# Prompt attention: value products of two query tiles joined to 176 columns, the mask added on the score bank

**Profile.** The page is one execution under the profiler, slowest core; times in us unless marked ns, Lnnn a source line. Parts: engine busy times, 40 slices in busy tenths (PEclk is TensorE's granted clock), DMA queues, the critical chain, the costliest instruction groups (busy, mean ns, idle before and its releaser), DMA issues.

```text
span 2773.1 us, 58914 instructions
## 1 busy us (share of the span) xinstructions
PE 2686.1 (97%) x25059; PEld 2546.8 (92%) x25059; DVE 1931.1 (70%) x2366; ACT 1094.9 (39%) x1615; POOL 339.3 (12%) x357
## 2 busy tenths in 40 slices
PE   8999999999999898899999999999998999999998
PEld 8998988888899667799989999999998999999997
DVE  3374554554554386787987787788777888888887
ACT  3221221222221375445535555555553333333331
POOL 3011101111010131111102222222220000000000
PEclk9999999999999999999999999999999999999999
DMA  7889999999999862377536666666678757565732
GB/s 241 295 315 403 413 407 412 405 409 406 411 405 373 301 201 98 104 211 203 149 118 204 189 202 180 199 192 193 188 235 278 242 180 239 161 218 173 235 98 95
DMA packets 542216, 691.84 MB, mean 249 GB/s; under 512 B 25723, under 2 KB 467164, under 8 KB 531538
## 3 DMA queue, kind: packets, MB, share of 16 engines
q1 hardware_dynamic: 465042, 477.59, 52.2%
q0 software_dynamic: 13872, 141.28, 12.5%
q10 hardware_dynamic: 63040, 69.21, 7.3%
HBM read 589.21 MB, written 98.79 MB: 248 GB/s over the span
## 4 chain that ended last, share of the span: by engine, by line
PE 47%; DVE 1%; DMA 1%; SPq 1%; issue 0%; ACT 0%; DVEq 0%; ACTq 0%
PE big_G L2390 15%; PE big_G L2392 15%; PE big_G L2391 15%; DMA raw<-in_w_down 1%; PE big_G L2499 1%; SPq L2245 0%; DMA raw<-in_w_up 0%; PE big_G L2495 0%; PE big_G L2497 0%; PE big_G L2496 0%; DVE raw L2679 0%; DVE wl L2667 0%; DVE base L2679 0%; SPq L2261 0%; DVE big_xl L2687 0%
## 5 line engine op out<-in xcount | busy, mean ns | idle before, releaser
L472 PE MATMUL prj_G<-prj_xh,prj_wh 128*128 128x280 f32 (+1 forms) x1696 | 500.5, 295 | 1.7 <-issue 1.7
L474 PE MATMUL prj_G<-prj_xh,prj_wl 128*128 128x280 f32 (+1 forms) x1696 | 495.2, 292 | 0.0
L473 PE MATMUL prj_G<-prj_xl,prj_wh 128*128 128x280 f32 (+1 forms) x1696 | 494.2, 291 | 0.0
L727 DVE STREAM_TRANSPOSE prj_kT<-base 128x4096 f32<-128x4096 f32 x64 | 284.4, 4444 | 259.3 <-PE prj_S L505 259.3
L2528 ACT ACTIVATE wh<-raw 128x768 fp32r<-128x768 f32 (+1 forms) x294 | 279.6, 951 | 373.0 <-PE big_G L2392 199.4
L2667 DVE TENSOR_TENSOR wl<-raw,wh 128x768 fp32r<-128x768 f32 (+1 forms) x294 | 329.6, 1124 | 119.8 <-ACT wh L2528 119.6
L472 PEld LDWEIGHTS prj_G<-prj_xh,prj_wh 128*128 128x128 f32 x1696 | 321.3, 189 | 25.9 <-issue 24.4
L2390 PE MATMUL big_G<-big_xh,wh 128*128 128x272 f32 x1168 | 338.7, 290 | 3.4 <-ACT base L2531 1.7
L2392 PE MATMUL big_G<-big_xh,wl 128*128 128x272 f32 x1168 | 338.2, 290 | 0.0
L2391 PE MATMUL big_G<-big_xl,wh 128*128 128x272 f32 x1168 | 336.5, 288 | 0.0
L2390 PE MATMUL big_G<-ff_window,wh 128*128 128x272 f32 x1116 | 322.6, 289 | 7.1 <-DVE wl L2667 7.1
(11 more groups left out here) (484 smaller groups left out, 6035.2 us busy)
## 6 DMA issues: line engine op xcount, KB each, us to landing
prj_v_nat<-in_cache_v SPq DMA_DIRECT2D x242, 512.0 KB, 8.1
raw<-in_w_up SPq DMA_DIRECT2D x128, 512.0 KB, 4.4
u_scratch<-base SPq DMA_DIRECT2D x60, 952.0 KB, 6.6
ff_window<-u_scratch SPq DMA_DIRECT2D x70, 816.0 KB, 7.3
prj_raw<-in_w_in ACTq DMA_DIRECT2D x103, 512.0 KB, 17.8
raw<-in_w_down SPq DMA_DIRECT2D x120, 384.0 KB, 4.7
raw<-in_w_out SPq DMA_DIRECT2D x60, 512.0 KB, 4.9
ff_left_over<-in_w_down SPq DMA_DIRECT2D x80, 192.0 KB, 6.4
```

The lines of the kernel that those rows point to most:

```text
L472: mm(out, w_hi[:, k, m], xh[:, k0 + k, cols], start=(first and k == 0), stop=False)
L473: mm(out, w_hi[:, k, m], xl[:, k0 + k, cols], start=False, stop=False)
L474: last = mm(out, w_lo[:, k, m], xh[:, k0 + k, cols], start=False, stop=(end and k == nk - 1))
L727: V.transpose(flat(kT[:, :, :, :, :].rearrange("p r h b i -> p r (h b i)")), flat(k_nat[k % 2][:, :, :]))\
```

**Starting point.**

| | before |
|---|---|
| median of 3 runs, us | 2782.72 (2782.23 to 2789.82) |
| profiled execution, its own time, us | 2774.81 |
| its span, us | 2773.1 |
| TensorE busy, share of span | 97% |
| VectorE busy | 70% |
| ScalarE busy | 39% |
| score products of full tiles, first and last start, us | 958.6 and 1047.2 |
| ScalarE: a sigmoid of 48x48, mean us | 0.295 |
| ScalarE: the copy of a head's values, 128x512, mean us | 0.586 |
| ScalarE: the copy of a head's output, 128x512, mean us | 0.592 |
| TensorE: a 128x48 value product of the tail, mean us | 0.267 |

**Computes.**

```python
def sb_attend(q, k, v, bias, q_pos, k_pos):
    z = (jnp.einsum('bqhd,bkhd->bhqk', q, k).astype(jnp.float32) * SB_SCALE
         + bias.astype(jnp.float32)[None, :, None, None])
    mask = k_pos[None, :] < q_pos[:, None]
    log_keep = jnp.where(mask, jax.nn.log_sigmoid(-z), 0.0)
    log_pass = lax.cumsum(log_keep, axis=3, reverse=True) - log_keep
    a = jnp.where(mask, jnp.exp(jax.nn.log_sigmoid(z) + log_pass), 0.0)
    return jnp.einsum('bhqk,bkhd->bqhd', a, v.astype(jnp.float32))
```

**Change tried.** The masks are now 0 where a key is seen and -1e30 where it is not. A further TensorE product (identity times mask, in fp32r) adds them to the scores in the bank, for the last 128 columns of a full tile and for the 48 own columns of the tail. ScalarE takes both sigmoids over the masked columns too, and VectorE's masking and its complement of the own columns are gone. The value products of the tail and of tile 3 become one product of 176 columns for each of the four full key tiles, in the place of tile 3's, and one of 48 columns for the tail's own keys. The copy of the values out of the bank and the copy of the head's output move from ScalarE to VectorE, the buffer of what is left is doubled, the evacuation of the tail's output moves one item later on VectorE, and TensorE's wait before the scores of tile 2 is for the item before the last one.

```diff
@@ -420,24 +420,25 @@
-            mask_tail, mask_lt = keep["mask_tail"], keep["mask_lt"]
-            same = mask_tail[:, 512:T].rearrange("p (g j) -> p g j", j=NQ)
-            G_.memset(mask_tail, 1.0).then_inc(consts, 1)
-            G_.memset(mask_lt, 1.0).then_inc(consts, 1)
+            mask_tail, mask_lt, not_prompt = (keep[x] for x in ("mask_tail", "mask_lt", "not_prompt"))
+            same = mask_tail.rearrange("p (g j) -> p g j", j=NQ)
+            G_.memset(mask_tail, 0.0).then_inc(consts, 1)
...
@@ -846,12 +847,13 @@
         kvn = [sb(f"kvn{i}", [P, 2, NTT, HD]) for i in range(2)]
         shared = sb("shared", [P, 6 * T + 1 + 8 * P])
         prob = [shared[:, i * T:(i + 1) * T] for i in range(2)]
-        left = shared[:, 3 * T:4 * T + 1]
+        left = [shared[:, 3 * T:4 * T + 1], sb("left1", [P, T + 1])[:, :]]
         attn = [shared[:, (4 + i) * T + 1:(5 + i) * T + 1] for i in range(2)] + [shared[:, 2 * T:3 * T]]
         attnT = [shared[:, 6 * T + 1 + 4 * P * i:6 * T + 1 + 4 * P * (i + 1)].rearrange("p (k n) -> p k n", k=4) for i in range(2)]
-        attnT4 = sb("attnT4", [P, NTT, TAIL])
+        attnT43, attnT4 = sb("attnT43", [P, 4, TAIL + P]), sb("attnT4", [TAIL, TAIL])
         own = sb("own", [P, NS])
-        mask_tail, mask_lt = keep["mask_tail"], keep["mask_lt"]
+        not_prompt = keep["not_prompt"]
+        unseen, unseen_tail = sb("unseen", [P, P], F32R), sb("unseen_tail", [TAIL, TAIL], F32R)
         mask_le, mask_tail_le = sb("mask_le", [P, P]), sb("mask_tail_le", [TAIL, TAIL])
         tn = sb("tn", [TAIL, HA])
         cols = sb("cols", [P, 2 * NTT * HM + HM + HA])
@@ -909,12 +911,12 @@
...
-         norm_done, w_hi0) = (sem(x) for x in (
+         norm_done, w_hi0, unseen_done, kv_dve) = (sem(x) for x in (
-             "norm_done w_hi0").split())
+             "norm_done w_hi0 unseen_done kv_dve").split())
@@ -1011,12 +1013,17 @@
                         pe.wait_ge(att_in[h % 2], 48 * (h // 2))
                     if i > 0:
                         pe.wait_ge(p_done, i)
-                    for bank, keys in ((S45[0], slice(0, 4 * P)), (S45[1], slice(4 * P, T))):
-                        last = mm(bank[0:TAIL, 0:keys.stop - keys.start], q_T[:, 4 * P:T], k_T[:, keys], start=True, stop=True)
+                    mm(S45[1][0:TAIL, 0:TAIL], q_T[:, 4 * P:T], k_T[:, 4 * P:T], start=True, stop=False)
+                    if i == 0:
+                        pe.wait_ge(unseen_done, 1)
+                    mm(S45[1][0:TAIL, 0:TAIL], ident_r[0:TAIL, 0:TAIL], unseen_tail[:, :], start=False, stop=True)
+                    last = mm(S45[0][0:TAIL, 0:4 * P], q_T[:, 4 * P:T], k_T[:, 0:4 * P], start=True, stop=True)
                 else:
-                    pe.wait_ge(p_done, i if n < 3 else i - 1)
+                    pe.wait_ge(p_done, i if n < 2 else i - 1)
                     w = (t + 1) * P
-                    last = mm(S45[(t + 1) % 2][:, 0:w], q_T[:, t * P:w], k_T[:, 0:w], start=True, stop=True)
+                    bank = S45[(t + 1) % 2]
+                    mm(bank[:, 0:w], q_T[:, t * P:w], k_T[:, 0:w], start=True, stop=True)
+                    last = mm(bank[:, w - P:w], ident_r[:, :], unseen[:, :], start=False, stop=True, skip_group_check=True)
                 last.then_inc(s_done, 1)
 
             def turn(i):
@@ -1029,7 +1036,7 @@
                     pe.wait_ge(aT_done, i - 1)
                 if n == 0:
                     pe.wait_ge(kv_act, h + 1)
-                    mm(B6[:, 320:320 + NS], along_row(tn[0:TAIL, h:h + 1], P), ident[0:TAIL, NMETA:TAIL], start=True, stop=True)
+                    mm(B6[:, 432:432 + NS], along_row(tn[0:TAIL, h:h + 1], P), ident[0:TAIL, NMETA:TAIL], start=True, stop=True)
                 for k in range(t + 1):
                     kr = TT[k][1]
                     last = tr(AT[i % 2][0:kr, k * r:(k + 1) * r], attn[i % 3][0:r, k * P:k * P + kr], ident[0:r, 0:r])
@@ -1039,20 +1046,25 @@
 
                 h, n = divmod(i, NTT)
                 t = ORDER[n]
-                r = TT[t][1]
+                if n == 0:
+                    return
                 pe.wait_ge(aT_done, i + 1)
-                if n == 0:
+                V_ = kvn[h % 2]
+                if n == 1:
                     pe.wait_ge(kv_act, h + 1)
-                if n == 1 and h > 0:
-                    pe.wait_ge(o_free, h)
-                elif n == 1:
-                    pe.wait_ge(state_taken, 1)
-                out = B6[:, 256:256 + TAIL] if t == 4 else B7[:, t * P:(t + 1) * P]
-                for k in range(t + 1):
-                    kr = TT[k][1]
-                    aT = attnT4[0:kr, k, :] if t == 4 else attnT[n % 2][0:kr, k, :]
-                    last = mm(out, kvn[h % 2][0:kr, 0, k, :], aT, start=(k == 0), stop=(k == t))
-                last.then_inc(o_ps, 1)
+                    pe.wait_ge(kv_dve, h + 1)
+                    if h > 0:
+                        pe.wait_ge(o_free, h)
+                    else:
+                        pe.wait_ge(state_taken, 1)
+                    for k in range(4):
+                        mm(B6[:, 256:256 + TAIL + P], V_[:, 0, k, :], attnT43[:, k, :], start=(k == 0), stop=(k == 3))
+                    mm(B6[:, 256:256 + TAIL], V_[0:TAIL, 0, 4, :], attnT4[:, :], start=False, stop=True, skip_group_check=True)\
+                        .then_inc(o_ps, 2)
+                else:
+                    for k in range(t + 1):
+                        last = mm(B7[:, t * P:(t + 1) * P], V_[:, 0, k, :], attnT[n % 2][:, k, :], start=(k == 0), stop=(k == t))
+                    last.then_inc(o_ps, 1)
 
             for i in range(ITEMS + 3):
                 h, n = divmod(i, NTT)
@@ -1226,12 +1238,12 @@
                     bias, bias_off = bias_tail[:, h:h + 1], bias_tail_not[:, h:h + 1]
                     A(seen[:, 4 * P:T], S45[1][0:r, 0:TAIL], ACT.Sigmoid, bias=bias8[0:r, h:h + 1], scale=SCALE)
                     A(seen[:, 0:4 * P], S45[0][0:r, 0:4 * P], ACT.Sigmoid, bias=bias, scale=SCALE)
+                    A(kept[:, 4 * P:T], S45[1][0:r, 0:TAIL], ACT.Sigmoid, bias=bias_not[0:r, h:h + 1], scale=-SCALE)
                     ins = A(kept[:, 0:4 * P], S45[0][0:r, 0:4 * P], ACT.Sigmoid, bias=bias_off, scale=-SCALE)
                 else:
                     bank = S45[(t + 1) % 2]
-                    ins = A(seen[:, 0:w], bank[0:r, 0:w], ACT.Sigmoid, bias=bias8[0:r, h:h + 1], scale=SCALE)
-                    if w > P:
-                        ins = A(kept[:, 0:w - P], bank[0:r, 0:w - P], ACT.Sigmoid, bias=bias_not[0:r, h:h + 1], scale=-SCALE)
+                    A(seen[:, 0:w], bank[0:r, 0:w], ACT.Sigmoid, bias=bias8[0:r, h:h + 1], scale=SCALE)
+                    ins = A(kept[:, 0:w], bank[0:r, 0:w], ACT.Sigmoid, bias=bias_not[0:r, h:h + 1], scale=-SCALE)
                 ins.then_inc(p_done, 1)
 
             def copy_aT(i):
@@ -1240,18 +1252,23 @@
                 r = TT[t][1]
                 bank = AT[i % 2]
                 ac.wait_ge(aT_ps, i + 1)
-                if t == 4:
+                if n < 2:
                     if h > 0:
-                        ac.wait_ge(o_ps, NTT * (h - 1) + 1)
-                    A(attnT4[:, 0:4, :], bank[:, 0:4 * r].rearrange("p (k r) -> p k r", k=4), ACT.Copy)
-                    A(attnT4[0:r, 4, :], bank[0:r, 4 * r:5 * r], ACT.Copy).then_inc(aT_done, 1)
+                        ac.wait_ge(o_ps, NTT * (h - 1) + 2)
+                    cols = slice(0, TAIL) if t == 4 else slice(TAIL, TAIL + P)
+                    ins = A(attnT43[:, :, cols], bank[:, 0:4 * r].rearrange("p (k r) -> p k r", k=4), ACT.Copy)
+                    if t == 4:
+                        ins = A(attnT4[:, :], bank[0:r, 4 * r:5 * r], ACT.Copy)
+                    ins.then_inc(aT_done, 1)
                 else:
-                    if i >= 3:
-                        ac.wait_ge(o_ps, i - 1 if n >= 3 else i - 2)
+                    if h > 0 or n == 4:
+                        ac.wait_ge(o_ps, {2: i - 2, 3: i - 4, 4: i - 1}[n])
                     A(attnT[n % 2][:, 0:t + 1, :], bank[:, 0:(t + 1) * P].rearrange("p (k r) -> p k r", k=t + 1),
                       ACT.Copy).then_inc(aT_done, 1)
 
             A(ident_r[:, :], ident[:, :], ACT.Copy)
+            A(unseen_tail[:, :], keep["mask_tail"], ACT.Copy)
+            A(unseen[:, :], keep["mask_lt"], ACT.Copy).then_inc(unseen_done, 1)
             ac.wait_ge(cols_taken, 1)
             for i in range(ITEMS + 3):
                 h, n = divmod(i, NTT)
@@ -1266,13 +1283,7 @@
                         ac.wait_ge(o_ps, NTT * (h - 1))
                     out = kvn[h % 2]
                     A(out[:, 1, 0:4, :], KV[1][:, :].rearrange("p (t d) -> p t d", t=4), ACT.Copy)
-                    A(out[:, 0, 0:4, :], KV[0][:, :].rearrange("p (t d) -> p t d", t=4), ACT.Copy)
                     A(out[0:TAIL, :, 4, :], B6[0:TAIL, 0:2 * HD].rearrange("p (n d) -> p n d", n=2), ACT.Copy).then_inc(kv_act, 1)
-                if n == 3 and h > 0:
```

(62 more changed lines are left out.)

**Predicted.** A loop through VectorE, TensorE and ScalarE, with no engine full, bounds attention: 1.0 us less and 0.8 more leave 0.2 less per head, 1.6 us over eight heads, giving 2781 us, 8 times in 10 between 2775 and 2787.

**After the run.** New time over old: 1.0056, so slower.

| | before | after |
|---|---|---|
| median of 11 runs each, us | 2782.72 (2776.32 to 2793.26) | 2802.12 (2795.61 to 2812.65) |
| ratio to before | | 1.0056, 95% interval 1.004 to 1.0072 |
| span of the profiled execution, us | 2773.1 | 2802.3 |
| last product of the projections before attention, us | 951.6 | 961.9 |
| scan of the tail tile, head 0 and head 7, us | 959.12, 1040.39 | 969.77, 1070.33 |

What follows compares the result with a forecast made beforehand.

Steps and rivals of the forecast that it cites:

- the strongest chance outside that for faster: Whole kernel: faster by over 0.3% had chance 0.12, within 0.3% 0.82, slower by over 0.3% 0.06.
- The loop that sets the stage: Attention, one head per 11.38 us: VectorE 7.30 us from tail tile to tile 2, then TensorE and ScalarE 4.08 us.
- VectorE's part of it: Tail tile to product of tile 2: masking and complement save 1.6 us, values copy adds 0.65, net 1.0 us less.
- The part of TensorE and ScalarE: After tile 2's product: joined products add 0.47 us, mask product about 0.1, 48-wide sigmoid 0.2 to 0.3; 0.8 us more.
- The way to slower that it named: Tail's evacuation behind VectorE's last tile delays next head's transposes; with dearer mask products 12.4 us per head, 2791.5 us.

**Why the prediction was wrong.**

The prediction was 2781 us (2775 to 2787), no change beyond 0.3%, and the strongest chance outside that for faster. The kernel came out at 2802.12 us, slower by 0.56%. In what follows a loop is one head's round in the trace, from VectorE's scan of the tail tile to the same scan in the next head; from head 0 to head 7 there are seven, and a steady one is any but the first.

**The main cause.** TensorE's joined value products (176 columns, for the tail and tile 3) may only start when the previous head's output has been copied out of its banks. The change gave that copy from ScalarE to VectorE and put it behind VectorE's tile 1. TensorE then stood idle for 1.27 us in every head that has a predecessor, and its granted clock fell. With only this copy back on ScalarE and all else of the change kept, the kernel took 2783.69 us against 2787.28 us of the kernel before run beside it, ratio 0.9987 (0.997 to 1.0004); with this copy alone moved in the kernel before, it took 2805.7 us, ratio 1.0084.

**The loop that sets the stage: right.** The prediction read a loop of VectorE from the tail tile to tile 2, then TensorE (transposes, value products, the next tail's scores), then ScalarE, with VectorE waiting at its end. The changed kernel still runs in that loop: between two products of tile 2 VectorE takes 6.11 us of 12.82, TensorE and ScalarE the rest.

**VectorE's part of it: the saving was right in kind, a little too small.** 1.0 us less was predicted, from 7.30 us. It measured 6.11 us (1025.85 to 1031.96), 1.19 us less. The copy of the values took 0.675 us against the estimated 0.65. The Trainium skill, page "VectorE: DVE Perf Modes", section "Rules for kernel authors", says that an element-wise operation that reads PSUM runs at the base rate; the trace agrees, with one rate for all widths of these copies, about 1 ns for each further column: 279 ns for 128 columns, 551 for 384 and 675 for 512.

**The part of TensorE and ScalarE: this step failed.** The sum was 4.08 us before plus 0.8, from VectorE's product of tile 2 to its start on the next tail. It measured 1025.85 - 1019.14 = 6.71 us at full clock, 2.63 more than before. Where they lie:

- from the product of tile 2 to the first value product, 0.43 became 1.87: 1.44 us, priced at nothing. The prediction left out the semaphore wait for the output copy, which was always met when ScalarE had the copy (it ended at 1001.48 in the trace of before, 0.65 us before these products). It counted the copy of the values among VectorE's new work, and of the output copy it said only that ScalarE lost a wide copy; it never asked when VectorE would reach it, and who waits for it;
- from there to the scores of the next tail, 0.99 became 1.72: 0.73 us, predicted 0.47. Here the prediction's sum slipped too: 0.124 us for 128 columns is 0.17 and not 0.15 for 176 "by columns", and the eight instructions took 0.171 us each (1021.01 to 1022.38); the two of 48 columns took 0.35 us together, priced at 0.26;
- from the scores to the first sigmoid, 1.19 became 1.46: 0.27 us, predicted 0.1;
- from the first sigmoid to VectorE's start, 1.47 became 1.66: 0.19 us, predicted 0.2 to 0.3.

With the output copy back on ScalarE a loop took 11.58 us, against 11.39 before and the predicted 11.2. So without the wait the change would have gained nothing in the steady loop either: VectorE saves 1.19 us, and the last three terms take 0.73 + 0.27 + 0.19 = 1.19. That is still no change, as forecast: the kernel then came out at 2783.69 us, inside the predicted range.

**The clock: not in the prediction at all.** At full clock the loop of 12.82 us would have cost about 1.4 us a head. The measured steady loops are 14.3 to 15.4 us, 14.85 on average, since TensorE's granted clock falls from 2.4 to 1.2 GHz for part of them. Adding up the six steady loops: (12.82 - 11.58) x 6 = 7.4 us for the wait, (14.85 - 12.82) x 6 = 12.2 us for the clock, (11.58 - 11.39) x 6 = 1.1 us for the rest; the first loop was 1.45 us shorter than before (11.49 against 12.94, at a granted clock of 1.00 against 0.87; this level differed between executions of the other kernels too, 1.00 with the output copy back on ScalarE and 0.87 with it one item earlier, so these 1.45 us are no gain of the change). That makes 19.3 us, the difference between the two traces from head 0 to head 7 (100.56 against 81.27). With filler products in TensorE's idle time, the wait kept, the granted clock stood at 1.00, a steady loop took 12.82 us, and the kernel 2791.43 us.

**The way to slower that it named: not the one.** It feared that the loop could run to 12.4 us (put at 2791.5 us in all; eight heads of 12.4 instead of 11.38 would be 2790.9), because the next head's transposes would wait for the tail's evacuation behind VectorE's last tile. In the trace VectorE waits 1.30 us for TensorE before that evacuation, ends it at 1023.31, and the transposes start at 1024.36, in TensorE's own order.

**What to carry to other kernels.**

When an evacuation moves to another engine, look up who waits for its semaphore, and price the wait from where the new engine's queue reaches it, not only the work: here 0.8 us of copying a head, placed behind 1.0 us of other work, cost 19 us in all, and with the same copy one item earlier the kernel was level with before (ratio 0.9992). In a loop that runs through several engines, count every semaphore on the path again after such a move, those that were always met too. Scale a wider product by all of its columns: the joined products took 0.73 us of the 1.19 that VectorE saved. And where a new wait makes TensorE idle in a stage of short products, allow for the clock: the wait itself was the smaller part of the loss (7.4 us, and 12.2 for the clock).

**What the runs showed of the hardware that was not expected.**

- With an idle time of 1.27 us per head, in a loop in which TensorE was busy for most of the rest, the granted clock of the changed kernel came down to 0.78 to 0.95 over whole loops. The same eight instructions of joined products took 1.43 us in one head and 2.69 us in the next. Ten instructions of filler per head (five products of 48 columns) held it at 1.00.
- The length of one wait does not decide it: in the kernel before with only the output copy moved, TensorE waited 1.79 us in every head that has a predecessor and kept full clock in the last four loops. Why the clock held there and fell in nearly every loop of the changed kernel was not settled.
- The next stage ran at different clocks in different executions. The value products of the mLSTM stage, behind attention, loaded their weights in 332 ns (median) in the profile of before, where the granted clock was 0.92 over the stage, and in 192 ns in that of after, at 1.00; their first and last lie 63.7 us apart before and 59.3 us after. This was no return for the clock lost in attention: with the output copy back on ScalarE, where attention lost none, it was 192 ns and 60.0 us too. The weight loads before, after, and with the copy back:

```profile
L1112 PEld LDWEIGHTS mix_G<-mix_vn,mix_shared x80: 186/332/338, 1061.4 to 1125.1; 128*128 128x128 f32 x80
```

```profile
L1124 PEld LDWEIGHTS mix_G<-mix_vn,mix_shared x80: 186/192/320, 1094.6 to 1153.9; 128*128 128x128 f32 x80
```

```profile
L1124 PEld LDWEIGHTS mix_G<-mix_vn,mix_shared x80: 186/192/338, 1072.9 to 1132.9; 128*128 128x128 f32 x80
```

  What set the level there stays open. So the stages behind a change have to be compared as well, as up to the norm's roots behind it: 179.5 us before, 198.9 after, 175.4 with the copy back.
- Projections with the same instructions ended between 951.6 and 970.0 us in six profiled executions, a spread as wide as the effect that was looked for. The loops of the stage, read within one trace, told apart what single executions could not.
